# Local attention: outputs split straight from PSUM, other banks, and a new order of the steps

**Trace summary.** The page is one execution under the profiler, slowest core; times in us unless marked ns, Lnnn a source line. Parts: engine busy times, 40 slices in busy tenths (PEclk is TensorE's granted clock), DMA queues, the critical chain, the costliest instruction groups (busy, mean ns, idle before and its releaser), DMA issues.

```text
span 2485.9 us, 40859 instructions
## 1 busy us (share of the span) xinstructions
PE 2472.9 (99%) x17088; PEld 2243.9 (90%) x17088; DVE 1815.1 (73%) x2178; ACT 1299.2 (52%) x1476; POOL 31.3 (1%) x64
## 2 busy tenths in 40 slices
PE   9999999999999999999999999999999999999999
PEld 8889998898898988998888889888999889899998
DVE  7858677677856777678667776785867867788755
ACT  5545455455534555465466554654545554544643
POOL 0000000000000000000000000000000000011000
PEclk9999999999999999999999999999999999999999
DMA  7554345544544455545543554455434554445452
GB/s 270 201 201 174 120 157 196 201 179 171 202 175 164 151 176 195 193 167 191 203 151 124 185 205 170 176 196 203 170 119 174 197 201 178 170 144 170 146 194 85
DMA packets 62266, 437.97 MB, mean 176 GB/s; under 512 B 7536, under 2 KB 7664, under 8 KB 10128
## 3 DMA queue, kind: packets, MB, share of 16 engines
q1 hardware_dynamic: 59472, 426.95, 47.8%
q0 software_dynamic: 2624, 8.52, 1.1%
HBM read 431.25 MB, written 1.05 MB: 174 GB/s over the span
## 4 chain that ended last, share of the span: by engine, by line
PE 94%; DVE 3%; ACT 2%; issue 1%; DMA 0%; SPq 0%; DVEq 0%; ACTq 0%
PE ps L778 20%; PE ps L875 14%; PE ps L888 12%; PE ps L906 11%; PE ps L877 7%; PE ps L894 6%; PE ps L907 5%; PE ps L811 5%; PE ps L827 2%; PE ps L909 1%; PE ps L910 1%; PE ps L911 1%; PE ps L1051 1%; PE ps L975 1%; PE ps L1175 1%
## 5 line engine op out<-in xcount | busy, mean ns | idle before, releaser
L1901 DVE TENSOR_TENSOR w_lo<-raw,w_hi 128x2048 fp32r<-128x2048 f32 x404 | 924.5, 2291 | 280.0 <-ACT w_hi L1434 271.0
L1434 ACT CAST w_hi<-raw 128x2048 fp32r<-128x2048 f32 x404 | 770.5, 1908 | 492.2 <-PE ps L907 214.6
L778 PE MATMUL ps<-right,w_hi 128*128 128x256 f32 x2112 | 390.9, 285 | 0.1
L778 PEld LDWEIGHTS ps<-right,w_hi 128*128 128x128 f32 x2112 | 332.2, 192 | 1.2 <-issue 0.3
L778 PE MATMUL ps<-right,w_lo 128*128 128x256 f32 x1056 | 298.7, 283 | 0.0
L906 PE MATMUL ps<-hidden,w_hi 128*128 128x512 f32 x768 | 269.2, 393 | 0.0
L875 PE MATMUL ps<-left,w_hi 128*128 128x512 f32 x736 | 256.7, 395 | 1.2 <-DVE left L1957 1.2
L875 PE MATMUL ps<-right,w_hi 128*128 128x512 f32 x736 | 256.7, 395 | 0.0
L1988 DVE TENSOR_TENSOR scratch<-ps,scratch 128x512 f32<-128x512 f32 x176 | 121.6, 691 | 155.6 <-ACT scratch L1470 155.6
L907 PE MATMUL ps<-hidden,w_lo 128*128 128x256 f32 x768 | 214.3, 279 | 0.0
L1487 ACT CAST hidden<-scratch 128x256 fp32r<-128x256 f32 x128 | 52.0, 406 | 300.8 <-DVE scratch L1996 300.8
(11 more groups left out here) (365 smaller groups left out, 4361.3 us busy)
## 6 DMA issues: line engine op xcount, KB each, us to landing
raw<-weights_dram SPq DMA_DIRECT2D x404, 1024.0 KB, 4.8
scratch<-scratch POOLq DMA_DIRECT2D x48, 64.0 KB, 1.9
raw<-weights_dram SPq DMA_DIRECT2D x2, 512.0 KB, 5.6
x<-x_t_dram SPq DMA_DIRECT2D x2, 512.0 KB, 7.2
scratch<-c_second_dram POOLq DMA_DIRECT2D x1, 1024.0 KB, 9.6
scratch<-p_t_dram POOLq DMA_DIRECT2D x4, 256.0 KB, 3.1
scratch<-mem_t_dram POOLq DMA_DIRECT2D x1, 1024.0 KB, 8.2
out_dram<-scratch SPq DMA_DIRECT2D x4, 256.0 KB, 2.6
```

The lines of the kernel that those rows point to most:

```text
L778: last = nc.tensor.matmul(bank(e, ring)[:, half * T:(half + 1) * T], l, r, start=(place == 0 and j == 0 and half == 0), stop=(place == KC ...
L1434: nc.scalar.copy(w_hi[:, m % SPLIT, :], raw[:, m % RAW, :]).then_inc(weights_hi, 1)
L1901: V.tensor_tensor(w_lo[:, m % SPLIT, :], raw[:, m % RAW, :], w_hi[:, m % SPLIT, :].bitcast(F32), ALU.subtract).then_inc(weights_split, 1)
```

**Starting point.**

| | before |
|---|---|
| median of 3 runs | 2487.77 us |
| the profiled execution, its own time | 2487.83 us |
| its span in the profile | 2485.9 us |
| TensorE matmul busy (PE) | 2472.9 us (99%) |
| TensorE weight load busy (PEld) | 2243.9 us (90%) |
| VectorE busy (DVE) | 1815.1 us (73%) |
| ScalarE busy (ACT) | 1299.2 us (52%) |
| chain that ended last | PE 94%, DVE 3%, ACT 2%, issue 1% |
| mean DMA rate | 176 GB/s |

**Reference program.**

```python
def swa_mixer(x, w_qkv, q_gain, k_gain, sinks, w_o):
    q, k, v = jnp.split(x @ w_qkv, [nq, nq + nk], axis=-1)
    q = rmsnorm(q.reshape(B, T, SW_HEADS, SW_HD), q_gain)
    k = rmsnorm(k.reshape(B, T, SW_KV_HEADS, SW_HD), k_gain)
    ...
    s = jnp.einsum('bnqkgd,bnskd->bnkgqs', qb, kk).astype(jnp.float32) * (SW_HD ** -0.5)
    ...
    s = s - slopes[:, :, None, None] * dist
    s = jnp.where(valid[None, :, None, None], s, -jnp.inf)
    ...
    probs = jax.nn.softmax(jnp.concatenate([s, sink], axis=-1), axis=-1)[..., :-1]
    o = jnp.einsum('bnkgqs,bnskd->bnqkgd', probs.astype(vv.dtype), vv).reshape(B, T, nq)
    return o @ w_o
```

**Change tried.**

1. The values' outputs are no longer copied to SBUF (`take`) and split there in four parts of 512 elements. ScalarE casts each group's output from its PSUM bank into the high operand, and VectorE subtracts that from the same bank into the low operand, eight times 256 elements. Counters that were shared with other mixers are adapted.
2. The values' unit accumulates in bank 5 in place of 3. The second sum of squares goes to bank 3 in place of 5.
3. The first four sums are issued behind the first six matmuls of unit 4, and no longer ahead of it. The third group's scores are issued ahead of the loop and of its wait for the scaled values. A step of the loop is now turn, scores three groups ahead, values of the group before; it was scores two ahead, turn, values.
4. VectorE puts off the norm of the fifth pair (`roots(4)`) until after `logits(3)`.

```diff
@@ -447,6 +447,10 @@
 
+        def gated_mixers(i):
+
+            return sum(k in ("hg", "ml") for k, _ in phases[:i])
+
         def operands(i):
...
@@ -545,8 +549,9 @@
         SW_V = S[:, 5120:5632].rearrange("p (b f) -> p b f", b=TB)
+        SW_V_BANK = 5
+        SW_SUM_BANKS = (4, 3, 6, 7, 4)
         SW_SQ = chunks(3 * UNIT, 8)
-        SW_O = chunks(6 * UNIT, 8)
 
...
@@ -596,6 +601,10 @@
 
+        def sw_output(G):
+
+            return slice(2 * G["quad"], 2 * G["quad"] + 2), slice(G["n"] * P, (G["n"] + 1) * P)
+
         def quad_groups(Q, K, V, pairs, window):
...
@@ -780,7 +789,7 @@
 
-            def project_tokens(n, e, a, ring=BANKS, besides={}):
+            def project_tokens(n, e, a, ring=BANKS, besides={}, into=None):
 
...
@@ -790,7 +799,8 @@
                         for j, (l, r) in enumerate(passes(n % SPLIT, a, k, wc, slice(b * P, (b + 1) * P), False)):
-                            last = nc.tensor.matmul(bank(e, ring)[:, b * T:(b + 1) * T], l, r,
+                            o = bank(e, ring) if into is None else ps[:, into, :]
+                            last = nc.tensor.matmul(o[:, b * T:(b + 1) * T], l, r,
                                                     start=(k == 0 and j == 0), stop=(k == KC - 1 and j == 2))
...
@@ -1255,13 +1265,17 @@
                     pe.wait_ge(m["sq"], p + 1)
-                    nc.tensor.matmul(ps[:, 4 + p % 4, :], halves,
+                    if p == 1:
+                        pe.wait_ge(bank_read, e0 + 2 + 4)
+                    nc.tensor.matmul(ps[:, SW_SUM_BANKS[p], :], halves,
                                      SW_SQ[:, 2 * (p % 4):2 * (p % 4) + 2].rearrange("p c t -> p (c t)"),
                                      start=True, stop=True).then_inc(m["sums"], 1)
                 mixer_head(i)
-                for p in range(4):
-                    sums(p)
-                project(n0 + 4, e0 + 4, XG)
+
+                def first_sums():
+                    for p in range(4):
+                        sums(p)
+                project(n0 + 4, e0 + 4, XG, besides={1: first_sums})
                 groups = quad_groups(SW_QK, SW_QK[:, 8:10], SW_V, 4, True)
...
@@ -1273,11 +1287,12 @@
                 pe.wait_ge(bank_read, e0 + 4 + 4)
-                project_tokens(n0 + 5, e0 + 5, XG, besides={5: first_scores, 6: lambda: scores(1)})
+                project_tokens(n0 + 5, e0 + 5, XG, besides={5: first_scores, 6: lambda: scores(1)}, into=SW_V_BANK)
+                scores(2)
                 pe.wait_ge(bank_read, e0 + 6 + 4)
                 for g in range(7):
-                    scores(g + 2)
                     turn(g)
+                    scores(g + 3)
                     if g:
...
@@ -1289,7 +1304,7 @@
                         if u == 0:
-                            pe.wait_ge(mo_ready, 4 * rcols(i) + k // 2 + 1)
+                            pe.wait_ge(att["taken"], att_before(i) + 2 * (k // 2) + 2)
                         for half in range(2):
...
@@ -1751,16 +1766,19 @@
                         ins = nc.scalar.activation(
-                            SW_SQ[:, 2 * (p % 4):2 * (p % 4) + 2].rearrange("p c t -> p (c t)"), ps[:, 4 + p % 4, :],
+                            SW_SQ[:, 2 * (p % 4):2 * (p % 4) + 2].rearrange("p c t -> p (c t)"), ps[:, SW_SUM_BANKS[p], :],
                             ACT.Ln, bias=EPSB, scale=1.0 / HD)
                     link(ins)
                     for p in range(p0, p1):
                         r = SW_SQ[:, 2 * (p % 4):2 * (p % 4) + 2]
                         nc.scalar.activation(r, r, ACT.Exp, scale=-0.5).then_inc(m["rs"], 1)
 
-                def operand(u):
-                    act.wait_ge(att["taken"], att_before(i) + 2 * u + 2)
-                    nc.scalar.copy(mo_hi[:, 2 * u:2 * u + 2], SW_O[:, 2 * u:2 * u + 2]).then_inc(mo_high, 1)
+                groups = quad_groups(SW_QK, SW_QK[:, 8:10], SW_V, 4, True)
+
+                def operand(g):
+                    act.wait_ge(att["out"], att_before(i) + g + 1)
+                    c, t = sw_output(groups[g])
+                    nc.scalar.copy(mo_hi[:, c, t], ps[:, 6 + g % 2, 0:T].rearrange("p (c t) -> p c t", t=P)).then_inc(m["high"], 1)
                 for p in range(4):
...
@@ -1768,21 +1786,23 @@
                 roots(4, 5)
-                exps, copies = attention(att_before(i), quad_groups(SW_QK, SW_QK[:, 8:10], SW_V, 4, True), ATT_SW)
+                exps, copies = attention(att_before(i), groups, ATT_SW)
                 exps(0)
                 for g in range(5):
                     exps(g + 1)
                     copies(g)
+                    if g:
+                        operand(g - 1)
                 exps(6)
-                operand(0)
-                operand(1)
                 copies(5)
+                operand(4)
                 copies(6)
+                operand(5)
                 exps(7)
-                operand(2)
+                operand(6)
                 high(n0 + 4 + SPLIT)
                 copies(7)
-                operand(3)
+                operand(7)
                 high(n0 + 5 + SPLIT)
...
@@ -1962,11 +1982,12 @@
 
-            def scale_tokens(n, e, dst, col, ring=BANKS):
+            def scale_tokens(n, e, dst, col, ring=BANKS, out_of=None):
 
                 dve.wait_ge(weights_used, n + 1)
+                src = pair(e % ring if out_of is None else out_of, True)
                 for b in range(TB):
-                    ins = V.tensor_scalar(dst[:, b], pair(e % ring, True)[:, b], rcol[:, col + b:col + b + 1], None,
+                    ins = V.tensor_scalar(dst[:, b], src[:, b], rcol[:, col + b:col + b + 1], None,
                                           ALU.mult)
...
@@ -2479,12 +2500,14 @@
 
-                def take(g):
-                    dve.wait_ge(att["out"], g0 + g + 1)
-                    dst, r, n = out(groups[g])
-                    V.tensor_copy(dst, ps[r, 6 + g % 2, 0:n * P].rearrange("p (c t) -> p c t", t=P)).then_inc(att["taken"], 1)
-
-                return logits, probs, take
+                def low_part(g):
+                    dve.wait_ge(high_ready, g + 1)
+                    c, t = sw_output(groups[g])
+                    values = ps[:, 6 + g % 2, 0:T].rearrange("p (c t) -> p c t", t=P)
+                    V.tensor_tensor(mo_lo[:, c, t], values, mo_hi[:, c, t].bitcast(F32),
+                                    ALU.subtract).then_inc(att["taken"], 1)
+
+                return logits, probs, low_part
 
...
@@ -2510,37 +2533,30 @@
                     roots(p)
-                logits, probs, take = attention(
-                    att_before(i), quad_groups(SW_QK, SW_QK[:, 8:10], SW_V, 4, True), ATT_SW,
-                    lambda G: (SW_O[:, 2 * G["quad"]:2 * G["quad"] + 2, G["n"] * P:(G["n"] + 1) * P], slice(0, P), 2))
-
-                def low_part(u):
-                    dve.wait_ge(mo_high, 4 * rcols(i) + u + 1)
-                    V.tensor_tensor(mo_lo[:, 2 * u:2 * u + 2], SW_O[:, 2 * u:2 * u + 2],
-                                    mo_hi[:, 2 * u:2 * u + 2].bitcast(F32), ALU.subtract).then_inc(mo_ready, 1)
+                logits, probs, low_part = attention(
+                    att_before(i), quad_groups(SW_QK, SW_QK[:, 8:10], SW_V, 4, True), ATT_SW, m["high"])
                 logits(0)
                 logits(1)
-                scale_tokens(n0 + 5, e0 + 5, SW_V, 0)
+                scale_tokens(n0 + 5, e0 + 5, SW_V, 0, out_of=SW_V_BANK)
                 probs(0)
-                roots(4)
                 logits(2)
                 for g in range(1, 5):
                     probs(g)
                     logits(g + 2)
-                    take(g - 1)
+                    if g == 1:
+                        roots(4)
+                    if g > 1:
+                        low_part(g - 2)
                 probs(5)
+                low_part(3)
                 probs(6)
                 logits(7)
-                take(4)
-                low_part(0)
-                low_part(1)
-                take(5)
+                low_part(4)
+                low_part(5)
                 probs(7)
-                low_part(2)
-                take(6)
+                low_part(6)
                 low(n0 + 4 + SPLIT)
-                take(7)
-                low_part(3)
+                low_part(7)
                 low(n0 + 5 + SPLIT)
```

More of the change, by code:

```diff
@@ L668, in build @@
                      "ml": "wif gates lin soft row cols ucol bcast arg exp scores w num den guard gexp nrm h sq sums rs done gate prod",
-                     "sw": "sq sums rs qk",
+                     "sw": "sq sums rs qk high",
                      "second": "xfinal memhi memready memsq memsum memsums memrs memcols sq sums rs x rot swapped roped gate gated mhi mlo merge merged high low post fsq fin frs turned vturn rows"
@@ L992, in w_out @@
                 for u in range(4):
-                    project(n + u, e + u, MO, (mo_ready, 4 * rcols(i)) if u == 0 else None, by=2)
```

(7 more changed lines are left out.)

**Effect.** The edit hardly moved the run time (+0.23%).

The changed kernel takes 2493.54 us (median of 14 runs, 2491.85 to 2497.17), the kernel before 2487.66 us (14 runs, 2487.02 to 2489.46). The ratio is 1.0023, with a 95% interval of 1.0016 to 1.003: slower by some 5.9 us, where 2.8 us less were forecast. The profiled execution took 2495.83 us, with a span of 2494.0 us, so it is one of the slower ones.

What follows compares the result with a forecast made beforehand. TensorE was taken to set the pace, with at most 6.1 us to win. Terms of 0.7, 0.2, 0.4 and 1.5 made about 2.8 us, so 2485.0 us was predicted, range 2483.0 to 2487.0.

Steps and rivals of the forecast that it cites:

- ScalarE takes eight casts from PSUM, which should fit in its gaps.: In the attention's loop: the eight new casts of outputs on ScalarE fit its idle gaps; no cost was counted for them.
- The strongest way to the other side: Last steps: nothing left between last turnings, casts delay ScalarE's copies; each step stalls a microsecond more, kernel takes 2489 us.
- Sums behind six matmuls, 0.7 us.: Before the last early sums: six matmuls of the next unit fill about 0.7 us of TensorE's 1.26 us wait.
- The early third scores 0.2 us: Bank 5 frees the third scores of a 1.17 us wait; the turning behind still waits for VectorE, so 0.2 us counted.
- the fifth norm put off 0.4 us: On VectorE: second normalising comes up to 0.9 us earlier, about half lost again before the third; 0.4 us in the sum.
- VectorE's waits in the loop 1.5 us: In the loop: subtractions replace copies one for one on VectorE, so the gain is mostly its waiting for values, about 1.5 us.
- The saved subtractions at the end bring nothing.: At the attention's end: the saved VectorE subtractions lie where TensorE hardly waits, so no gain was counted for them.
- All of it passes to the end, since TensorE bounds what follows.: Behind the attention: the whole gain of about 2.8 us reaches the kernel's end, as TensorE bounds what follows.

**Why the prediction was wrong.**

**The main cause.** The change closes a ring between two engines that each run their list in order. ScalarE's list is: exponentials of group g+1, copy of g, cast of g-1's output, exponentials of g+2. TensorE's list is: turn g, scores g+3, values g-1. The cast waits for values g-1; they stand behind scores g+3; these use the banks of group g+1 and wait for its exponentials; and the exponentials of g+2 stand behind the cast. So exponentials, scores, values and cast run one after the other in the steps where the scores wait, those of groups 5, 6 and 7 (numbered from 0): 9.6 us for two groups at full clock, where the kernel before took 7.11 us. From the start of the values of group 0 to those of group 3 it is 14.62 us, against 10.06 before. Opening the ring in any of three ways took the loss away. The changed kernel takes 2493.54 us where the kernel before takes 2487.66, and in a second comparison 2493.59 where that takes 2488.92. In a third, where the kernel before takes 2488.86 us, the kernel takes 2487.9 us with values ahead of scores (the same order of instructions built again took 2488.22), 2486.94 us with the casts one step later on ScalarE, and 2486.57 us with the outputs by way of SBUF and all else as changed. The first of these swaps two calls on TensorE and touches no other engine.

**The clock made it worse in part of the executions.** In one profiled execution of the changed kernel, TensorE had been busy for 1.3 of the 3 us before 1310; from about 1311 on it ran at 1.2 GHz, half the clock. The same came back at 1321, after a wait of 1.8 us. The mean granted clock was 0.57 in the windows of 4 us from 1311 and from 1321, against 1.00 between them (columns: window, length, busy time of PE, PEld, DVE, ACT and POOL, granted clock, DMA share, GB/s):

```profile
1311.00:1315.00 4.00, 4.00 (x28) 2.92 (x28) 2.21 (x7) 0.29 (x2) 0.00 (x0) 0.57 0.00 0
1315.00:1321.00 6.00, 3.45 (x33) 2.61 (x31) 3.06 (x12) 4.68 (x22) 0.00 (x0) 1.00 0.00 0
1321.00:1325.00 4.00, 3.85 (x20) 2.81 (x22) 1.48 (x6) 0.58 (x3) 0.00 (x0) 0.57 0.00 2
```

The attention's stretch, from the end of unit 3's matmuls to the end of the first two output units, took 65.1 us there. In a second profiled execution of the same program the clock was full throughout the stretch, which took 62.1 us. The kernel before needs 58.0, and the changed kernel with its ring opened 57.4. So at full clock the ring makes the attention 4.1 us longer than before, or 4.7 us longer than the same work without the ring, and the falls of the clock cost 3.0 us more where they came: each of the two steps at half clock took 1.5 us more from cast to cast (7.01 and 7.06 us against 5.50). The Trainium skill, in TensorE: Matmul & The Clock Gate, section HAM oscillation — how this bites in real kernels, tells of a kernel in which waits of about 3 to 5 us for transfers, between bursts of matmuls, make the gate throttle TensorE again. The waits here are shorter, 1.8 us at most in TensorE's matmul rows: the first of these executions shows the fall behind them all the same (0.57), the second, with the same waits, doesn't (1.00). So what makes the clock fall, and how often it does, isn't settled. The run list gives only a mean clock over the whole program, to three digits: the four of 14 runs with 0.997 took 2494.9 to 2497.2 us, the ten with 0.998 took 2491.9 to 2494.9 us. Filling most of the waits with matmuls of no use for the result did not lower the time (2494.01 against 2493.59 us), and in the profiled execution the clock then fell behind the one wait that was left unfilled (1.7 us in the matmul rows, 1.9 in those of the weight loads).

**Point by point.**

- *"ScalarE takes eight casts from PSUM, which should fit in its gaps."* This is the step that failed. As load they do fit: 0.38 us each, and ScalarE was busy for less than half of the time between 1310 and 1330 us. But a gap in an in-order list is no room for an instruction that waits for another engine. The prediction put the casts at nothing because they are short, and did not ask what they wait for and what stands behind them. ScalarE waited 11.2 us for values ahead of seven of the casts, and with the ring this makes the attention 4.1 us longer at full clock, where 2.8 us less were forecast.
- *The strongest way to the other side, 2489 us by stalls of a microsecond in the last steps.* The right suspects (scores a step earlier, casts in ScalarE's list), but seen at the end only, and the two as separate costs. The loss comes in the middle of the loop, in the steps of groups 5, 6 and 7, and only when both are there. Scores a step earlier with the outputs by way of SBUF take 2486.57 us, and the casts with scores in their old place 2487.9 us; both agree with the kernel before (2488.86 us) within the intervals of their ratios. That its 2489 us lies nearer to the measured 2493.54 is luck.
- *Sums behind six matmuls, 0.7 us.* Held. From the end of unit 3's matmuls to the fifth sum it is 14.84 us before and 14.14 us in every kernel with this part of the change.
- *The early third scores 0.2 us, the fifth norm put off 0.4 us, and VectorE's waits in the loop 1.5 us.* This step failed too, in its size: with the ring open the three together bring 0.6 us, not 2.1. With values ahead of scores, or with the outputs by way of SBUF, from the fifth sum to the first output matmul it is 28.7 us, against 29.3 before; with the casts a step later it is 29.1. The waits moved more than they went: before the scores they fell from 1.9 to 1.0 us, and before the turns they rose from 3.7 to 4.6 us (weight loads' idle time, 1290 to 1332 us, with values ahead of scores; L1229 belongs to the scores, L1245 to the turns):

```profile
L1229 PEld LDWEIGHTS ps<-distances 128*128 128x128 f32 x48 | 6.1, 189 | 1.0 <-issue 0.7 <-ACT scratch L1737 0.3
...
L1245 PEld LDWEIGHTS ps<-common,scratch 128*128 128x128 f32 x48 | 5.1, 140 | 4.6 <-DVE scratch L2500 2.4 <-issue 2.3
```

- *The saved subtractions at the end bring nothing.* True, and the end even lost in the kernels that split from PSUM with the ring open: from the first output matmul to the end of the stretch it takes 14.6 us with values ahead of scores and 14.2 with the casts a step later, where the kernel before takes 13.9. The kernel with the outputs by way of SBUF takes 13.9 too, which is why its stretch is 1.3 us shorter than before and theirs 0.6 us. In the kernel with values ahead of scores the last turn waits 0.69 us for VectorE; that this wait is the whole of the difference is argued, not tested. So no kernel that was built reaches the 2.8 us of the forecast.
- *"All of it passes to the end, since TensorE bounds what follows."* Held, with the sign of a loss: the attention's stretch is 7.1 us longer, and behind it the profiled executions before and after take the same 1148.2 us. The other 0.9 us of the 8.1 between the two spans lie ahead of the stretch, by chance (there, two profiles of the same changed kernel differ by 1.5 us).

What a closed ring looks like in a profile, once one knows it: several engines well under full in the same window, long waits on both sides of one pair of engines, and no instruction that has grown longer at the same clock.

**What to carry to other kernels.**

Before an instruction that waits for engine B is put into engine A's loop, follow its wait back: what stands ahead of the awaited instruction in B's list, and does any of that wait for something that A issues in the same step? If so, the two engines run in turn, however short the instruction is; issue it a step later on A, or move the awaited work ahead of the one that waits on B. When two orders are compared, write both lists out over two steps: a call at the end of a step and the same call at the start of the next are one order. Two changes that are harmless one by one (deeper prefetch on one engine, a new consumer on the other) should be drawn as one graph of waits before they are made together.

**What the runs showed that I had not expected.**

TensorE can come to half clock behind waits as short as 1 to 2 us, with matmuls between them: one execution had two falls of some 3.4 us each in the attention (0.57 over two windows of 4 us), another none, with the same program and the same waits. In the kernel before, whose longest wait in the loop was 1.2 us, the clock was full through the attention, and so it was in the profiles with the ring open. That the waits bring the fall is not shown, and a fall is nothing special to the changed kernel. All eight profiles have one near 790 to 805 us, far ahead of the attention, which a page of 40 slices of 62 us rounds away. In the kernel before it came at 791 us, with TensorE shown busy all the time from 780 us on (columns as above):

```profile
780.00:790.00 10.00, 10.00 (x48) 8.14 (x47) 7.65 (x9) 3.62 (x2) 0.00 (x0) 1.00 0.50 165
790.00:795.00 5.00, 5.00 (x19) 3.91 (x17) 4.74 (x10) 2.82 (x5) 0.00 (x0) 0.66 0.50 175
795.00:800.00 5.00, 4.59 (x17) 3.69 (x17) 4.15 (x14) 1.77 (x3) 0.00 (x0) 0.75 0.36 152
```

So the clock is compared here over the same stretch of each kernel, and not over the whole program.
